# Weight loads that replace a split block: one request of 1 MB made into two of 512 KB

**Profiler page.** How to read it: one execution, slowest core, us unless ns; L and a number is a source line. 1 busy time by engine, 2 the same in 40 slices (tenths; PEclk the granted TensorE clock), 3 DMA queues, 4 the chain that set the end, 5 groups by cost and what they waited for, 6 DMA issues and landing times.

```text
span 1010.2 us, 13724 instructions; the slowest of 8 cores (1003.7 to 1010.2 us)
## 1 busy us (share of the span) xinstructions
PE 832.0 (82%) x5638; PEld 429.3 (42%) x5638; DVE 297.9 (29%) x594; ACT 241.3 (24%) x378; POOL 289.5 (29%) x456
## 2 busy tenths in 40 slices
PE   8799999999999999999989658666666666666664
PEld 6577666666666666666643112111111111111111
DVE  4741545454634164545434040000000000000012
ACT  4133344344424243445231011000000000000000
POOL 2235252625352425252520012222222222200001
PEclk9999999999999999999999989999999999999998
DMA  9999999999999999999999999999999999999997
GB/s 284 339 322 307 331 341 345 330 337 338 337 325 327 341 341 331 339 339 338 316 333 341 341 330 344 343 335 337 345 342 318 348 344 340 332 336 333 324 341 283
DMA packets 47662, 335.86 MB, mean 332 GB/s; under 512 B 5296, under 2 KB 6384, under 8 KB 8048
## 3 DMA queue, kind: packets, MB, share of 16 engines
q1 hardware_dynamic: 47312, 333.92, 98.0%
q10 hardware_dynamic: 288, 1.06, 0.4%
HBM read 329.90 MB, written 5.06 MB: 332 GB/s over the span
## 4 chain that ended last, share of the span: by engine, by line
PE 52%; DMA 43%; DVE 3%; SPq 1%; issue 1%; ACT 0%; DVEq 0%; ACTq 0%
DMA w_raw<-in_weights 43%; PE acc L681 24%; PE grp L692 8%; PE grp L693 7%; PE grp L694 7%; PE turned L713 2%; PE ssd L800 1%; PE ssd L770 1%; PE ssd L790 1%; DVE x L1083 1%; PE ssd L737 0%; DVE w_low L997 0%; SPq L589 0%; PE ssd L762 0%; DVE dt_steps L1027 0%
## 5 line engine op out<-in xcount | busy, mean ns | idle before, releaser
L681 PE MATMUL acc<-w_raw,x 128*36 128x512 f32 (+1 forms) x704 | 170.8, 601 | 91.2 <-DMA w_raw<-in_weights 86.8
L692 PE MATMUL grp<-x_pack,w_high 128*128 128x258 f32 x640 | 186.2, 291 | 1.8 <-DVE w_low L997 1.8
L693 PE MATMUL grp<-x_pack,w_high 128*128 128x258 f32 x640 | 182.3, 285 | 0.0
L694 PE MATMUL grp<-x_pack,w_low 128*128 128x258 f32 x640 | 180.4, 282 | 0.0
L1318 POOL TENSOR_TENSOR w_low<-w_raw,w_high 128x384 fp32r<-128x384 f32 x81 | 108.9, 1354 | 228.1 <-ACT w_high L848 228.1
L681 PE MATMUL acc<-w_raw,x_back 128*50 128x512 f32 x704 | 164.3, 601 | 0.0
L692 PEld LDWEIGHTS grp<-x_pack,w_high 128*128 128x128 f32 x640 | 120.7, 189 | 29.7 <-issue 24.8
L681 PE MATMUL acc<-w_raw,hidden 128*36 128x512 f32 x344 | 84.7, 599 | 47.4 <-DMA w_raw<-in_weights 47.4
L681 PEld LDWEIGHTS acc<-w_raw,x 128*36 128x36 f32 x704 | 34.5, 114 | 209.2 <-DMA w_raw<-in_weights 158.3
L694 PEld LDWEIGHTS grp<-x_pack,w_low 128*128 128x128 f32 x640 | 122.4, 191 | 0.0
L693 PEld LDWEIGHTS grp<-x_pack,w_high 128*128 128x128 f32 x640 | 121.6, 190 | 0.0
(11 more groups left out here) (210 smaller groups left out, 726.5 us busy)
## 6 DMA issues: line engine op xcount, KB each, us to landing
w_raw<-in_weights SPq DMA_DIRECT2D x306, 1024.0 KB, 15.6
w_raw<-in_weights SPq DMA_DIRECT2D x3, 768.0 KB, 23.3
state_s<-in_state SPq DMA_DIRECT2D x1, 2048.0 KB, 17.3
out_ssm_p<-state_p SPq DMA_DIRECT2D x1, 2048.0 KB, 22.4
out_ssm_s<-state_s SPq DMA_DIRECT2D x1, 2048.0 KB, 23.6
x_raw<-in_x ACTq DMA_DIRECT2D x2, 516.0 KB, 9.6
x_raw<-in_x SPq DMA_DIRECT2D x2, 516.0 KB, 11.2
w_raw<-in_weights SPq DMA_DIRECT2D x2, 512.0 KB, 13.8
```

What stands on the lines that cost most here:

```text
L681: ins = pe.matmul(acc_of(n)[at:at + slab_tokens(n), 0:cols], standing(kind, i, k), raw[:, place_of(s), j * cols:(j + 1) * cols], start=k < ...
L692: pe.matmul(out, whi[:, SPLITS[s] % HIGHS, c], x_pack[:, k, 0, :], start=first, stop=False)
L693: pe.matmul(out, whi[:, SPLITS[s] % HIGHS, c], x_pack[:, k, 1, :], start=False, stop=False)
L694: ins = pe.matmul(out, wlo[:, place_of(s), c], x_pack[:, k, 0, :], start=False, stop=last)
```

**Old kernel.**

- time, median of 3 (lowest to highest): 1009.93 us (1009.82 to 1012.04)
- the profiled execution's own time: 1012.07 us
- its span on the slowest core (all cores): 1010.2 us (1003.7 to 1010.2)
- TensorE, share of the span: 82%
- VectorE, ScalarE, GpSimd: 29%, 24%, 29%
- traffic: 335.86 MB, mean 332 GB/s
- requests of 1 MB for weights: 306
- chain that ended last: TensorE, DMA: 52%, 43%

**Task.**

```python
proj = x @ w_in                       # D_MODEL 2048 -> z, xBC, dt, pool, gates
z, xbc, dt_raw, pool_in, gate_raw = jnp.split(proj, IN_SPLITS, axis=-1)
xbc, new_conv = causal_dwconv(xbc, s_conv, conv_w, conv_b)
y, new_ssm = ssd_scan(xs, dt, a, bm, cm, s_ssm)
y_a = gated_rmsnorm(y + d_skip * xs, z, norm_w) @ w_br
y_b, new_pool = pool_mix(pool_in, s_pool, start_pos, w_pool, pool_scale)
mix = (g_a * y_a + g_b * y_b) @ w_out
x1 = layer_norm(ALPHA * x + mix)
h, new_ffn = causal_dwconv(x1 @ w_up, s_ffn, fconv_w, fconv_b)
x2 = layer_norm(ALPHA * x1 + (silu(hg) * hv) @ w_down)
```

**Patch.** The 40 blocks whose place in the ring was a split block's are loaded as two requests, one for each step. The first waits until the first step of the old block has been used; the second, as before, for the whole of it. Each row of such a request holds 4 KB instead of 8 KB. The request for `state` (2 MB) stands behind a fixed number of loads (`STATE_BEHIND = 32`), which now count the halves.

```diff
-LOADS = [(at, 0, columns(b)) for at, b in enumerate(BLOCKS)]
+FREED_BY_HALVES = {at + RING for at, b in enumerate(BLOCKS) if b in _split}
+LOADS = []
+for _at, _b in enumerate(BLOCKS):
+    if _at in FREED_BY_HALVES and columns(_b) == 2 * STEP:
+        LOADS.extend([(_at, 0, STEP), (_at, 1, STEP)])
+    else:
+        LOADS.append((_at, 0, columns(_b)))
...
                 at, first, cols = LOADS[n]
-                if at >= RING:
+                if at >= RING and cols == STEP and first == 0 and at in FREED_BY_HALVES:
+                    sp.wait_ge(used, FIRST_STEP[at - RING] + 1)
+                elif at >= RING:
                     sp.wait_ge(used, FIRST_STEP[at - RING + 1])
```

**Predicted.** The prediction took TensorE and the DMA to bound the first half, the weight stream the second. It summed 1009.9 - 1 (earlier requests) + 0.5 (4 KB rows) = 1009.4 us, in a range of 1004.5 to 1014.5 us.

**Effect.** New time over old: 1.0089, so slower.

The kernel after takes 1020.42 us in the median of 4 runs (from 1018.61 us), against 1009.91 us before; the ratio is 1.0089, with a 95% interval of 1.0065 to 1.0113, so it is 0.9% slower, some 9 us. The profiled execution took 1022.03 us, its slowest core (core 3) spans 1020.2 us, the cores 1006.5 to 1020.2 us. In one of the four runs (1039.40 us, left out of the ratio), and in most runs of the experiments and of the kernel before beside them, some cores had a lower granted clock, so an experiment is read from the four cores of the die that kept its clock (the undisturbed die), as the median over the runs of the slowest of the four, beside the same four cores with the kernel before; in runs 8 and 9 only executions count in which all four stayed above 0.975.

What follows compares the result with a forecast made beforehand.

Steps and rivals of the forecast that it cites:

- the term for the short rows: First half: 40 MB in 4 KB pieces take 119 us; half a per cent slower would add 0.5 us.
- What the sum made of a delay: First half: TensorE has no idle time to give back; gains count only as bytes ahead when the second half begins.
- The gain of asking early: First half: 40 half blocks asked about 2.9 us earlier win a quarter of some 4 us DMA idleness, -1 us.
- The state was counted at nothing: First half: the state's 2 MB, about 6 us of traffic, come some 20 us earlier, into 4% idle DMA; nothing counted.
- Who set the pace in the two halves: First half: TensorE and DMA both at their limit; second half: the weight stream at 339 GB/s sets the end.
- strongest counter case: First half: 4 KB pieces 5% slower, 119 us become 125, stream 6 us behind, kernel takes 1015 us.

Runs made afterwards that it cites:

- runs 8 and 9: Kernel before, 40 blocks in two requests by every other partition: 1012.5 us against 1012.1; all loads in 4 KB rows plus column cut: 1034.2 us against 1012.1.

**Why the prediction was wrong.**

**The main cause.** A block that is fetched as two requests cut by columns streams more slowly in the first half of this kernel, where the weights had almost no time in hand (40 to 500 us). With only the cut left of the change (the state asked for where it was, both halves asked for at the old moment) the slowest core of a die took 1019.3 us against 1012.0 us on one chip and 1021.5 us against 1011.9 us on another, 7.3 and 9.6 us; the whole change cost 0.9%, about 9 us. In the trace of the whole change the stream moves 303 GB/s from 40 to 60 us instead of 340 (core 3), with the DMA engines just as busy, and 322 GB/s from 100 to 200 us instead of 335; TensorE then runs dry for a while that ends at 118 to 124 us, and loses 2.0 to 7.4 us of the 50 from 100 to 150 us on each of the eight cores. It has next to no idle time up to 500 us to make that up from.

**The step that failed** is the term for the short rows: "if they run half a per cent slower, that is +0.5 us". It had no row behind it, and it measured 7.3 and 9.6 us in the two runs in which nothing but the cut was left. About 3.4 us of that are the length of the rows: when 127 blocks of the second half were cut, where the DMA alone sets the pace, the rate fell from 339 to 330 GB/s, 2.7%, and the 40 blocks of the change are 41.9 MB, 124 us at 337 GB/s (the forecast took 40 MB and 119 us). The rest belongs to the cut by columns, which the forecast did not know as a cost of its own. The Trainium skill's page "DMA: Bandwidth & Descriptors", section "Why small descriptors are slow", states a fixed cost of about 3 cycles a packet beside 32 bytes a cycle; an estimate from it is 131 cycles for the 128 of a 4 KB row against 259 for the 256 of an 8 KB row, 1.2% more per byte for 4 KB than for 8 KB. The measured 2.7% is more than double, and the measurement decides.

**What the sum made of a delay held in the large and missed a part.** It took every gain and loss of the stream as bytes that are ahead or behind when the second half begins. So it came: by 500 us core 3 had moved 161.8 MB instead of 165.7, and the missing 3.9 MB are 11.6 us at 339 GB/s, beside a span that is 10.5 us longer. What it left out is how the deficit grows on the way. The trace of the kernel before showed TensorE busy for 100.00 of 100 us beside a DMA share of 1.00, both at their limit, so a hole in TensorE's work is not made up before 500 us. Such a hole is also dearer than its length: after the 5.1 us pause the matmuls start 0.21 us apart instead of 0.12 for some 6 us, and the granted clock from 125 to 130 us is 0.57. Not every slower stream makes a hole: with every load in uncut 4 KB rows it ran at 331 GB/s instead of 335 from 100 to 300 us, and TensorE stayed busy throughout.

**The gain of asking early was forecast at 1 us and is nothing that the time shows**: 1019.65 us with the early request, 1019.3 us without. The reason given, that four blocks are in flight and an earlier request only lengthens a queue, fits it.

**The state was counted at nothing, rightly.** Asked for six blocks early in the kernel before it left the time where it was, 1011.4 us against 1012.0 us. In the cut kernel it only moves the hole: with the state early the hole ends at 118 to 124 us on every core, with the state in its old place at 133 to 134 us or at 171 to 172 us on the four cores read, and the time is about the same (1019.65 us).

**Who set the pace in the two halves was right**, and from 600 us on the trace after is like the one before. The forecast's strongest counter case, 4 KB pieces 5% slower, pointed the right way and came near: its 6 us stand beside the 7.3 and 9.6 measured. But it named a slower rate of short rows, of which 2.7% and not 5% was found, so it came near in part by luck; and 6 us on 1009.9 make 1015.9, not the 1015 it gave, while the range ended at 1014.5 us.

**What short rows do and do not do.** With every load in 4 KB rows but each block one request the stream ran at about 330 GB/s throughout (1026.6 us against 1010.6 us), yet TensorE had no hole over 1.1 us before 320 us. With the same 40 blocks in two requests of whole 8 KB rows, every other partition each, nothing was lost that shows (1012.5 us against 1012.1 us). Short rows and the cut by columns together had the early holes again (1034.2 us against 1012.1 us). So the early loss belongs to the cut by columns, not to the number or size of the requests, nor to a mix of row lengths. Why the stream has spells of 285 to 328 GB/s, by core, when it fetches one half of every row at a time is open: in the second half, with all blocks cut, it held 330 GB/s like uncut short rows, so the cut is not slow everywhere. No run here looked at the addresses.

**What to carry to other kernels.**

Where the trace shows an engine and the DMA both at their limit, price a change of the load's shape first: there is little slack in which a slower stream could hide. Here asking earlier bought nothing, with four loads already in flight. If a load has to be made in smaller requests, cut it so that each row stays whole and all the partitions' range is reached (every other partition), not by columns and not into the lower and upper half. When a hole moves as one part of the change is put back but the time stays, that part was not the cause.

**What the runs showed of the hardware.**

- Rows of 4 KB instead of 8 KB in a saturated load stream: 329 to 333 GB/s instead of 338 to 341 (700 to 900 us, eight cores), whether a block was one request or two.
- Two requests of 512 KB over every other partition with 8 KB rows: no loss that shows, 336 GB/s from 100 to 300 us. The Trainium skill's page "DMA: Bandwidth & Descriptors", section "Rules for kernel authors", asks for 1 MiB and 128 partitions a request for the highest bandwidth; with several requests in flight, 80 requests of 512 KB and 64 partitions among those of 1 MB kept this case's full rate too.
- The same requests over partitions 0 to 63 and 64 to 127: 277 GB/s from 100 to 300 us on the slowest core, and 1150.94 us for the kernel, though only 40 of 311 blocks were cut so.
- Requests cut by columns: spells of 285 to 328 GB/s at a DMA share of 0.98 to 1.01, at 40 to 60 us (five traces, eight cores each), where loads not cut so have 335 to 345 GB/s.
- TensorE after a pause of 5.1 us: a granted clock of 0.57 from 125 to 130 us, and matmuls that start 0.21 us apart instead of 0.12.
